# An arena larger by eight words in a one-core, two-block network kernel

### What is the reference?

```python
def swiglu_ffn(h, w_gu, w_dn):                 # 1024 -> 2 x 2816 -> 1024
    gate, up = jnp.split(h @ w_gu, 2, axis=-1)
    return (jax.nn.silu(gate) * up) @ w_dn
...
def squared_relu_mlp(h, w_up, w_down):         # 1024 -> 4096 -> 1024, twice
    return jnp.square(jax.nn.relu(h @ w_up)) @ w_down
...
    x = x + g1 * (jnp.concatenate([attn, hg, fn], axis=-1) @ w_out[l])
    x = x + g2 * swiglu_ffn(modulate(x, ...), w_gate_up[l], w_down[l])
...
    x = x + mixer(h, ev_w_in[i], ..., ev_w_out[i])      # and od_w_in, od_w_out
    x = x + squared_relu_mlp(rms_norm_2(x, mlp_norm[layer]), w_up[layer], w_down[layer])
```

### What does the change do?

`ARENA` grows from 23272 to 23280 words. `PARTS` stays 12288 words, so `LOW1` and `LOW2` grow from 10984 to 10992 words (43936 to 43968 bytes, 686.5 and 687 times 64), and the filler `rest` of a feed-forward from 232 to 240 words. Tensors above them move up by 32 bytes; no instruction is added, removed or reordered.

```diff
-        ARENA = 22760 + 512
+        ARENA = 22768 + 512
         held = []
...
         PARTS = 2 * KD * T + 4 * 1024
         upper = [ExitStack()]
         LOW1 = ARENA - PARTS
         LOW2 = ARENA - PARTS
...
             fsb("rest", [P, LOW1 - 2 * KD * T - 5 * T], F32)
             act_lo = fsb("act_lo", [P, 16, T], F32R)
             wsp = fsb("wsp", [P, 2, 2, 1024], F32R)
```

### Where does the old version spend its time?

The page is one execution under the profiler, slowest core; times in us unless marked ns, Lnnn a source line. Parts: engine busy times, 40 slices in busy tenths (PEclk is TensorE's granted clock), DMA queues, the critical chain, the costliest instruction groups (busy, mean ns, idle before and its releaser), DMA issues. The chain is left out here.

```text
span 2361.1 us, 30387 instructions
## 1 busy us (share of the span) xinstructions
PE 2259.8 (96%) x12790; PEld 1676.8 (71%) x12790; DVE 986.2 (42%) x1683; ACT 752.8 (32%) x1241; POOL 193.9 (8%) x214
## 2 busy tenths in 40 slices
PE   7999999889999999999999999999998999999997
PEld 4746555768888877864677888877875667888885
DVE  4123366443332324856344423423347654432433
ACT  3233211323222222453243312322125653331331
POOL 1004100000000000032000000000225540000000
PEclk9999999899999998999999999998999999999999
DMA  7240012212123112201021222213410012222110
GB/s 321 98 179 36 1 73 98 83 72 107 59 112 115 45 67 96 97 1 73 36 108 72 107 75 104 107 40 109 143 47 26 2 50 94 79 100 107 72 72 36
DMA packets 17110, 195.83 MB, mean 83 GB/s; under 512 B 2000, under 2 KB 3152, under 8 KB 5072
## 3 DMA queue, kind: packets, MB, share of 16 engines
q1 hardware_dynamic: 15824, 189.67, 21.5%
q10 hardware_dynamic: 1152, 4.23, 0.4%
HBM read 189.70 MB, written 2.10 MB: 81 GB/s over the span
## 5 line engine op out<-in xcount | busy, mean ns | idle before, releaser
L1776 DVE TENSOR_TENSOR wsp_mlp<-ring,wsp_mlp 128x1024 fp32r<-128x1024 f32 x128 | 156.8, 1225 | 453.2 <-ACT wsp_mlp L1721 453.2
L1721 ACT CAST wsp_mlp<-ring 128x1024 fp32r<-128x1024 f32 x128 | 134.4, 1050 | 371.4 <-PE psum L1707 364.5
L1704 PE MATMUL psum<-hs_mlp,wsp_mlp 128*128 128x512 f32 x512 | 203.9, 398 | 1.8 <-DVE xT L1467 1.8
L1704 PE MATMUL psum<-act_hi_mlp,wsp_mlp 128*128 128x512 f32 x512 | 205.4, 401 | 0.0
L1707 PE MATMUL psum<-act_hi_mlp,wsp_mlp 128*128 128x512 f32 x512 | 203.2, 397 | 0.0
L1706 PE MATMUL psum<-hs_mlp,wsp_mlp 128*128 128x512 f32 x512 | 202.8, 396 | 0.0
L1707 PE MATMUL psum<-hs_mlp,wsp_mlp 128*128 128x512 f32 x512 | 201.8, 394 | 0.0
L1706 PE MATMUL psum<-act_lo_mlp,wsp_mlp 128*128 128x512 f32 x512 | 199.8, 390 | 0.0
L1776 DVE TENSOR_TENSOR wsp_ffn<-ring,wsp_ffn 128x1024 fp32r<-128x1024 f32 x66 | 80.9, 1225 | 246.2 <-ACT wsp_ffn L1721 246.2
L1721 ACT CAST wsp_ffn<-ring 128x1024 fp32r<-128x1024 f32 x66 | 69.3, 1049 | 269.4 <-PE psum L1707 269.4
L1704 PE MATMUL psum<-hs_ffn,wsp_ffn 128*128 128x512 f32 x352 | 139.9, 398 | 8.4 <-DVE hs_ffn L1588 8.4
(11 more groups left out here) (462 smaller groups left out, 3886.6 us busy)
## 6 DMA issues: line engine op xcount, KB each, us to landing
ring<-weights SPq DMA_DIRECT2D x85, 2048.0 KB, 7.9
ring<-weights SPq DMA_DIRECT2D x3, 1024.0 KB, 4.8
xT<-xin SPq DMA_DIRECT2D x2, 1024.0 KB, 6.6
cst<-consts ACTq DMA_DIRECT2D x1, 1841.0 KB, 12.4
ring<-weights SPq DMA_DIRECT2D x1, 1280.0 KB, 5.2
mixT<-ctxin ACTq DMA_DIRECT2D x1, 1024.0 KB, 14.8
ring<-weights SPq DMA_DIRECT2D x2, 512.0 KB, 3.3
hT<-arena_low SPq DMA_DIRECT2D x8, 128.0 KB, 2.3
```

Source lines behind the costliest of these rows:

```text
L1704: pe.matmul(tile_bank(g, j), w_hi, src[0][:, k0 + i, :], start=(first and i == 0), stop=False)
L1721: act.copy(wsp[:, q % 2, 0, :], raw_view(q)).then_inc(s["w_hi"], 1)
L1776: dve.tensor_tensor(wsp[:, q % 2, 1, :], raw_view(q), wsp[:, q % 2, 0, :].bitcast(F32), ALU.subtract).then_inc(s["w_lo"], 1)
```

### How long did it take before?

| what | value |
|---|---|
| median of three runs | 2366.68 us (2363.26 to 2370.27) |
| the profiled execution's own time | 2362.86 us |
| span of the profiled execution | 2361.1 us |
| mean granted TensorE clock | 0.979 of full speed |
| TensorE matmul busy | 2259.8 us (96%), 12790 matmuls |
| TensorE weight load busy | 1676.8 us (71%) |
| VectorE, ScalarE, GpSimd busy | 986.2, 752.8, 193.9 us |

### Did it help?

Change in run time: -0.37%.

The changed kernel takes 2355.94 us (median of 15 runs, 2352.35 to 2367.50), the kernel before beside it 2366.68 us (15 runs, 2362.67 to 2372.08). The ratio is 0.9963, 95% interval 0.9947 to 0.9979. So about 10 us are gained, where 26 were forecast. Both traces hold the same instructions in the same numbers on every engine, and the matmuls in the same order.

What follows compares the result with a forecast made beforehand. The prediction took TensorE's matmul pace to bound the kernel in the split products; gains of 15 us in the up and 11 us in the down products, 26 us, gave 2341 us, 8 times in 10 between 2334 and 2382 us.

Steps and rivals of the forecast that it cites:

- TensorE bounds the feed-forwards and only its pace counts: Feed-forward split products: TensorE is busy without a gap, no other engine is near its limit, so all 26 us count.
- The projections keep their pace: Mixer projections: both operands stand alike within 64 bytes, 227.7 and 226.3 ns per matmul before, and no change was forecast.
- The strongest other way: Projections and act_lo: 1632 and 688 matmuls lose about 6 ns each, 14 us, giving 2381 us; slower by over 0.3%: 0.30.
- If it counts that both operands stand alike within 64 bytes: Feed-forwards, all operands at 32 after the change: 2592 up and 2064 down products get faster, 26 us in all.
- the terms: Feed-forwards: up products gain about 5.9 ns each, 15 us; down products about 5.3 ns each, 11 us.
- The sign: Whole kernel: faster by over 0.3% got 0.58, within 0.3% 0.12, slower by over 0.3% 0.30.
- The shorter matmul with `act_lo`: Down product before: act_lo, alone in standing like its weights within 64 bytes, has 390 against 394 ns, taken as support.

### Why was the prediction wrong about the cause and the size?

Three kinds of product are spoken of: the up and down products of the feed-forwards, whose stationary operand is `wsp` (the weights) and whose moving one is `hs` (up) or `act_hi` and `act_lo` (down); and the projections of the mixers, `hs` against `wsp` in another layout. Pace is the time from the start of one matmul to the start of the next.

Main cause of the measured outcome: the 32 bytes by which the change moves the weights away from `hs` and `act_hi` turn the distance between them from 416 into 448 modulo 512 bytes, and with it the pace of the up products goes from 233.3 to 228.9 ns. That is 2592 times 4.4 ns, 11.4 us gained; the down products go from 232.2 to 233.3 ns and lose 2064 times 1.1 ns, 2.2 us. This sum, 9.2 us, is nearly all of the 10 us measured: at nearly the same mean clock (0.980 against 0.979) the changed kernel's span was 10.6 us shorter, of which 1.7 us was less time at half clock. That the distance is the cause was shown by leaving the arena as it was and moving `hs`, `act_hi`, `tmp` and `rbc` alone: at a distance of 0 or 256 modulo 512 both kinds of product ran at 226.7 to 226.9 ns, and the kernel took 2344.85 and 2342.49 us. The arena larger by 24 words in place of 8, which makes the distance 0 by moving the weights, gave the same pace and 2341.81 us. The size of the effect at 448 is less firm: with the weights left in place and 120 filler words laid ahead of `act_hi`, which makes the distance 448 as well, the MLPs had the changed kernel's pace, 228.9 ns up and 233.3 down, but in the one trace the up products of the first feed-forward ran at 233.3 ns. Why is open.

Point by point:

- *TensorE bounds the feed-forwards and only its pace counts.* Right. Its waits in their products are few and short (8.4, 3.1 and 1.8 us in total), the same in both traces, and times worked out from pace and clock alone met the measured spans within 3 us.
- *The projections keep their pace when both operands move from 0 to 32 within 64 bytes.* Right: 227.3 ns before and after.
- *The strongest other way, that a moving operand at a multiple of 64 is fast by itself, with 2381 us.* Did not occur: with the arena larger by 24 words every operand of the feed-forwards is at 32, and all their matmuls ran at 226.7 to 226.8 ns.
- *If it counts that both operands stand alike within 64 bytes, the up products gain 5.9 and the down products 5.3 ns, 26 us.* This is the step that failed. The pace of the projections was put down to their likeness within 64 bytes, but they also stand alike within 256 and 512 bytes, and the trace before had no case that told these apart. After the change the operands of the feed-forwards stand alike within 64 bytes but 448 bytes apart modulo 512, and the up products gained 4.4 ns in place of 5.9, and the down products lost 1.1 ns in place of gaining 5.3. At distances 0 and 256 the terms did come out, 6.6 and 5.3 ns, 28 us by pace.
- *The sign.* Faster was forecast and faster came, but by luck: the reason given for it is not the rule, and the same 32 bytes made the down products slower. The stated range held the measured time because it reached from the one forecast (2341 us) to its opposite (2381 us); no sum in it gave a time near 2356.
- *The shorter matmul with `act_lo`, 390 against 394 ns, as a sign of likeness.* It hid the wider rule: `act_lo` lies 32768 bytes from its weights, a multiple of 512. After the change `act_lo` kept that distance, and its steps rose from 228.4 to 231.4 ns all the same. One operand's steps are not its own: they follow a rhythm that its neighbours share in.
- *What the clock would do was left out.* That is not why the gain was small, as the comparison at nearly the same mean clock shows. The faster layouts show its size: in the three traces at distance 0 or 256 the half-speed time up to the last product was 99 to 106 us against 88.7 before, so 5 to 9 us of the 28 us were lost again.

The Trainium skill, TensorE: Matmul & The Clock Gate, section Step-by-step: what each phase is for, states that the streaming operand and the weight load have SBUF read ports of their own, and that "Loading the next tile's weights doesn't steal SBUF read bandwidth from the running matmul". These traces don't measure the ports. But with nothing changed but where the moving operand lies (`hs`, `act_hi` and two helper tensors moved by 416 bytes), the up products' pace went from 233.3 to 226.7 ns, so here the two reads seem not to be without effect on each other.

### What carries over to other kernels?

Where TensorE runs without a gap and each matmul loads new weights, look at the time from start to start in stages of the same shape: a difference of 2 to 3% there can be the distance between stationary and moving operand. In this kernel the full pace came where that distance was a whole multiple of 256 bytes (0 and 256 modulo 512), and not at 384, 416 or 448, so a multiple of 64 or 128 was not enough; filler words that were there already were used for it and cost no time. And where a trace shows two properties together, here operands that stand alike within 64 and within 256 bytes, ask which kernel would part them before the price of one is forecast.

### What was not expected of the hardware?

- The pace at distances 416 and 448 modulo 512 is a fixed rhythm: in the first MLP's up product before, steps of 238, 231 and 231 ns repeat; after, 226, 229 and 231 or 232. At 384 the up products' steps spread from 228 to 241 ns. At distances 0 and 256 there are hardly any but 226 and 227.
- One and the same distance can give two rhythms: at 448 the up products of the first feed-forward ran at 228.9 ns in two traces of the changed kernel and at 233.3 in that of the kernel with 120 filler words moved ahead of `act_hi`, where the operands stand elsewhere in memory. The times of that kernel's other executions suggest that most of them had the fast rhythm, so the addresses alone may not decide it.
- Full fp32 matmuls showed no difference between two other distances: the gated scan's `hT` and the short convolution's `xT`, by the sizes of the tensors 448 and 352 bytes modulo 512 from their weights in `ring`, both have a median of 592 ns and mostly steps of 429 ns before. No run has one of them at a multiple of 256, so whether they could be faster there is open.
- Why 256 bytes, and what in the reading of the two operands makes it so, no run here shows.
